# A 2048-wide layer pair in float32: inputs split in quarters between the first weight pieces, and the memory's norm and transpose placed among the column groups of the mixer's output projection

## The diff under test

Four things are done. (1) The two split classes take the input part by part, and four quarters of the input (4 of 16 chunks each) are split in turn with the first weight pieces in the RWKV projection, in the mixer's output projection and in the second layer's input projection. (2) In the MLP the block that split the input is gone; its quarters are split ahead of the first four weight pieces inside the main block, and GpSimd's clearing waits for the fourth low piece. (3) The memory's norm and transpose leave the cross attention: ScalarE squares and sums it after the first column group's pieces, TensorE turns all 16 chunks by transposes (before, 10 by transposes and 6 by products), in three portions after groups 0, 1 and 2, and VectorE scales them to `mem_t` during groups 1, 2 and 3. (4) The loops over groups in `mixer_out` and the last turn of two loops of `rwkv_project` are written out.

```diff
@@ -281,15 +281,14 @@
         unit = self.first + 2 * (x // 4) + half
         return self.k.ring[:, unit % SLOTS, :, x % 4 * P:(x % 4 + 1) * P]
 
-    def input_high(self, act, u):
-        for n in range(2):
-            act.activation(self.u_hi[:, 8 * n:8 * n + 8], u[:, 8 * n:8 * n + 8, :], ACT.Copy).then_inc(self.k.act_sem, 1)
-
-    def input_low(self, dve, u):
-        for n in range(2):
-            dve.wait_ge(self.k.act_sem, self.k.act_n + n + 1)
-            dve.tensor_tensor(self.u_lo[:, 8 * n:8 * n + 8], u[:, 8 * n:8 * n + 8, :],
-                              self.u_hi[:, 8 * n:8 * n + 8].bitcast(F32), ALU.subtract)
+    def input_high(self, act, u, n, chunks=8):
+        own = slice(chunks * n, chunks * n + chunks)
+        act.activation(self.u_hi[:, own], u[:, own, :], ACT.Copy).then_inc(self.k.act_sem, 1)
+
+    def input_low(self, dve, u, n, chunks=8):
+        own = slice(chunks * n, chunks * n + chunks)
+        dve.wait_ge(self.k.act_sem, self.k.act_n + n + 1)
+        dve.tensor_tensor(self.u_lo[:, own], u[:, own, :], self.u_hi[:, own].bitcast(F32), ALU.subtract)
 
     def high(self, act, x, halves, turn=None):
         k, at = self.k, self.at
@@ -347,15 +346,27 @@
         row = 2 * p % UNIT_KC
         return self.k.ring[:, unit % SLOTS, row:row + 2, :].rearrange("p c n -> p (c n)")
 
-    def input_high(self, act, x):
-        for n in range(2):
-            act.activation(self.x_hi[:, 8 * n:8 * n + 8], x[:, 8 * n:8 * n + 8, :], ACT.Copy).then_inc(self.k.act_sem, 1)
-
-    def input_low(self, dve, x):
-        for n in range(2):
-            dve.wait_ge(self.k.act_sem, self.k.act_n + n + 1)
-            dve.tensor_tensor(self.x_lo[:, 8 * n:8 * n + 8], x[:, 8 * n:8 * n + 8, :],
-                              self.x_hi[:, 8 * n:8 * n + 8].bitcast(F32), ALU.subtract)
+    def input_high(self, act, x, n):
+        act.activation(self.x_hi[:, 4 * n:4 * n + 4], x[:, 4 * n:4 * n + 4, :], ACT.Copy).then_inc(self.k.act_sem, 1)
+
+    def input_low(self, dve, x, n):
+        dve.wait_ge(self.k.act_sem, self.k.act_n + n + 1)
+        dve.tensor_tensor(self.x_lo[:, 4 * n:4 * n + 4], x[:, 4 * n:4 * n + 4, :],
+                          self.x_hi[:, 4 * n:4 * n + 4].bitcast(F32), ALU.subtract)
+
+    def first_high(self, act, x):
+
+        for n in range(4):
+            self.input_high(act, x, n)
+            if n < 2:
+                self.high(act, 0, (2 * n, 2 * n + 1))
+        self.high(act, 0, range(4, 8))
+
+    def first_low(self, dve, x, half):
+
+        for n in (2 * half, 2 * half + 1):
+            self.input_low(dve, x, n)
+            self.low(dve, 0, (2 * n, 2 * n + 1))
 
     def high(self, act, g, pieces, turn=None):
         k, at, n = self.k, self.at, self.PIECES
...
@@ -1166,16 +1179,24 @@
 
         @block.scalar
         def _(act):
-            tiles.input_high(act, u)
-            with act.Fori(0, 3) as i:
-                for m in range(8):
+            for half in range(2):
+                for n in (2 * half, 2 * half + 1):
+                    tiles.input_high(act, u, n, 4)
+                tiles.high(act, 0, (half,))
+            with act.Fori(0, 2) as i:
+                for m in range(1, 9):
                     tiles.high(act, m, (0, 1), turn=i)
+            for m in range(17, 24):
+                tiles.high(act, m, (0, 1))
 
         @block.vector
         def _(dve):
             s.eng = dve
 
-            tiles.input_low(dve, u)
+            for half in range(2):
+                for n in (2 * half, 2 * half + 1):
+                    tiles.input_low(dve, u, n, 4)
+                tiles.low(dve, 0, (half,))
             s.step(dve.tensor_scalar(k.one_less_mu[:], cols_of(k, "mu"), -1.0, 1.0, ALU.mult, ALU.add))
             s.step(dve.tensor_scalar(k.one_less_ka[:], cols_of(k, "k_a"), -1.0, 1.0, ALU.mult, ALU.add))
             s.settle()
@@ -1184,7 +1205,6 @@
                 s.step(dve.tensor_scalar(now, ps[:, 0:T], less, None, ALU.mult))
                 s.settle()
                 dve.scalar_tensor_tensor(later, ps[:, 0:T - 1], mu, later, ALU.mult, ALU.add).then_inc(k.ft_free, 1)
-            tiles.low(dve, 0, (0, 1))
             with dve.Fori(0, 2) as i:
                 s.loop(i, 8)
                 for m in range(8):
...
@@ -1555,9 +1575,15 @@
     return [(first + c // per_unit, (c % per_unit) * rows_per_chunk, at_col) for c in range(chunks)]
 
 
-def mixer_out(nc, k, rows, mixed, x):
-
-    first, t0 = rows.first, k.tt
+def mixer_out(nc, k, rows, mixed, x, mem, mem_t, mem_in):
+
+    first, t0, u = rows.first, k.tt, k.norm_uses
+    k.norm_uses += 1
+    diag, turned = 9 * u, 9 * u + 1
+    factors, ready = mem_t[:, KC - 1, :], bank(k, 3)[:, 0:T]
+
+    def pair(b):
+        return bank(k, b % 3)
     with nc.Block(no_gpsimd_drain=True) as block:
         @block.sync
         def _(sp):
@@ -1568,16 +1594,39 @@
 
         @block.tensor
         def _(pe):
-            with pe.Fori(0, 2) as i:
-                for g in range(2):
-                    rows.group(pe, g, turn=i)
+            def turn(pairs):
+                for b in pairs:
+                    if b >= 3:
+                        pe.wait_ge(k.norm_diag, diag + 4 + b - 2)
+                    for c in (2 * b, 2 * b + 1):
+                        for t in range(TT):
+                            at = c % 2 * T + t * P
+                            mm = pe.transpose(pair(b)[:, at:at + P], mem[:, t, c * P:(c + 1) * P], const(k, "ident"))
+                    mm.then_inc(k.norm_mm, 1)
+            rows.group(pe, 0)
+            pe.wait_ge(k.norm_diag, diag + 3)
+            for t in range(TT):
+                mm = pe.matmul(ready[:, t * P:(t + 1) * P], const(k, "ones"), k.diag[:, t, :], start=True, stop=True)
+            mm.then_inc(k.norm_mm, 1)
+            turn(range(3))
+            rows.group(pe, 1)
+            turn(range(3, 6))
+            rows.group(pe, 2)
+            turn(range(6, 8))
+            rows.group(pe, 3)
 
         @block.scalar
         def _(act):
-            rows.input_high(act, mixed)
-            with act.Fori(0, 2) as i:
-                for g in range(2):
-                    rows.high(act, g, range(8), turn=i)
+            rows.first_high(act, mixed)
+            for t in range(TT):
+                act.wait_ge(mem_in[t], 16)
+                act.activation(mem_t[:, 8 * t:8 * t + 8, :].rearrange("p a b -> p (a b)"), mem[:, t, :], ACT.Square,
+                               accum_out=k.ssq[:, t:t + 1]).then_inc(k.norm_ssq, 1)
+            act.wait_ge(k.norm_ssq, 2 * u + 2)
+            act.activation(k.rms[:, 0:TT], k.ssq[:, 0:TT], ACT.Sqrt, bias=k.eps[:, 0:1], scale=1.0 / D)\
+               .then_inc(k.norm_rms, 1)
+            for g in range(1, 4):
+                rows.high(act, g, range(8))
 
         @block.vector
         def _(dve):
@@ -1586,18 +1635,38 @@
                     dve.wait_ge(k.tt_done, t0 + 2 * g + t + 1)
                     at = x[:, t, g * COLS:(g + 1) * COLS]
                     dve.tensor_tensor(at, at, bank(k, 4 + (t0 + 2 * g + t) % 4), ALU.add).then_inc(k.tt_free, 1)
-            rows.input_low(dve, mixed)
-            for g in range(4):
+            def take(pairs):
+                for b in pairs:
+                    dve.wait_ge(k.norm_mm, turned + b + 1)
+                    for c in (2 * b, 2 * b + 1):
+                        ins = dve.scalar_tensor_tensor(mem_t[:, c, :], pair(b)[:, c % 2 * T:c % 2 * T + T], col(k, "mem_norm", c),
+                                                       factors, ALU.mult, ALU.mult)
+                    if b < 5:
+                        ins.then_inc(k.norm_diag, 1)
+            for half in range(2):
+                rows.first_low(dve, mixed, half)
+            dve.wait_ge(k.norm_rms, u + 1)
+            dve.reciprocal(k.rstd[:, 0:TT], k.rms[:, 0:TT]).then_inc(k.norm_diag, 1)
+            dve.wait_ge(k.norm_diag, diag + 1)
+            for t in range(TT):
+                dve.tensor_scalar(k.diag[:, t, :], const(k, "ident"), k.rstd[:, t:t + 1], None, ALU.mult)\
+                   .then_inc(k.norm_diag, 1)
+            for g in range(1, 4):
                 rows.low(dve, g, range(4))
-                if g:
-                    add(g - 1)
+                add(g - 1)
+                if g == 1:
+                    dve.wait_ge(k.norm_mm, turned)
+                    dve.tensor_copy(factors, ready).then_inc(k.norm_diag, 1)
                 rows.low(dve, g, range(4, 8))
+                if g == 1:
+                    dve.wait_ge(k.norm_diag, diag + 4)
+                take(range(3 * g - 3, min(3 * g, 8)))
             add(3)
-    k.act_n += 2
+    k.act_n += 4
     rows.end(4)
 
 
-def cross_attention(nc, k, x, scope_sb, mem, h_t, mem_t, mem_in):
+def cross_attention(nc, k, x, scope_sb, h_t, mem_t):
 
 
 
...
@@ -2065,17 +2133,10 @@
 
 
 def mlp(nc, k, f, mod, x, u, u_hi, u_lo):
-    with nc.Block(no_gpsimd_drain=True) as block:
-        @block.scalar
-        def _(act):
```

(62 more changed lines are left out.)

## The program it belongs to

```python
u = rmsnorm(h, mix_norm_w[l])
p = u @ w_in[l]                                             # 2048 x (4112 + 3328)
o_dn = deltanet_group(p[..., :DN_COLS], ...)
o_rw = rwkv7_group(p[..., DN_COLS:], ...)
h = h + jnp.concatenate([o_dn, o_rw], axis=-1) @ w_out[l]   # 2048 x 2048
h = h + memory_cross_attention(rmsnorm(h, xa_norm_w[l]), rmsnorm(mem, mem_norm_w[l]),
                               xa_wq[l], xa_wk[l], xa_wv[l], xa_wo[l])
h = h + squared_relu_mlp(rmsnorm(h, ffn_norm_w[l]), ffn_w1[l], ffn_w2[l])   # hidden 8192
...
h = rms_norm(x, norm1_g[l]) * (1.0 + scale1) + shift1       # second layer
proj = h @ w_in[l]                                          # 2048 x 2560
...
```

## The kernel as it stood

| What | Value |
|---|---|
| Time, median of 3 runs (range) | 2546.53 us (2545.34 to 2548.73) |
| The profiled execution's own time | 2547.53 us |
| Its span in the trace | 2545.9 us |
| TensorE matmuls busy | 2268.4 us, 89% of the span |
| VectorE busy | 1335.5 us, 52% |
| ScalarE busy | 789.8 us, 31% |
| Granted TensorE clock, mean of the span | 0.922 of full speed |
| RWKV projection, 312.0 to 452.9 us | TensorE busy 140.85 of 140.9 us, VectorE 78.25 us, granted clock 0.98 |
| Mixer's output projection, 713.8 to 802.3 us | TensorE busy 88.5 of 88.5 us, VectorE 41.34 us, granted clock 0.98 |
| MLP, 970.5 to 1692 us | TensorE busy 720.34 of 721.5 us, VectorE 588.84 us, granted clock 0.99 |
| Memory's norm on TensorE: 4 matmuls that spread the factors; the last 12 of its 32 tiles, as products | 0.85 us; 4.37 us |

### Its profile

The page is one execution under the profiler, slowest core; times in us unless marked ns, Lnnn a source line. Parts: engine busy times, 40 slices in busy tenths (PEclk is TensorE's granted clock), DMA queues, the critical chain, the costliest instruction groups (busy, mean ns, idle before and its releaser), DMA issues. The chain is left out here.

```text
span 2545.9 us, 40044 instructions
## 1 busy us (share of the span) xinstructions
PE 2268.4 (89%) x17032; PEld 1829.4 (72%) x17032; DVE 1335.5 (52%) x1604; ACT 789.8 (31%) x917; POOL 18.6 (1%) x62
## 2 busy tenths in 40 slices
PE   7998799878889987999999999997979787888884
PEld 7998799677867657899999899985854443444441
DVE  4776655565453125888787988865552411111112
ACT  4444333311243024434343434335430211111110
POOL 0000000000000000000000000000000000000000
PEclk8999899877889998999999999998989788889987
DMA  5453035100044316888798888845420599999998
GB/s 207 180 198 133 2 132 198 58 2 1 2 184 179 133 59 250 334 332 321 283 356 321 323 323 325 341 152 205 187 98 33 233 419 426 427 423 427 422 428 330
DMA packets 67288, 597.51 MB, mean 235 GB/s; under 512 B 9518, under 2 KB 9774, under 8 KB 16686
## 3 DMA queue, kind: packets, MB, share of 16 engines
q1 hardware_dynamic: 56906, 572.15, 56.2%
q10 hardware_dynamic: 9216, 12.60, 1.4%
q0 software_dynamic: 1008, 10.49, 1.0%
HBM read 674.88 MB, written 14.68 MB: 271 GB/s over the span
## 5 line engine op out<-in xcount | busy, mean ns | idle before, releaser
L2052 ACT ACTIVATE ffn_w_hi<-ffn_raw 128x2048 fp32r<-128x2048 f32 x128 | 245.0, 1916 | 372.0 <-PE psum L2097 368.7
L2059 DVE TENSOR_TENSOR ffn_w_lo<-ffn_raw,ffn_w_hi 128x2048 fp32r<-128x2048 f32 x128 | 292.6, 2289 | 90.7 <-ACT ffn_w_hi L2052 90.7
L2095 PE MATMUL psum<-u_hi,ffn_w_hi 128*128 128x256 f32 x1024 | 293.9, 287 | 15.0 <-DVE ffn_w_lo L2059 13.9
L2096 PE MATMUL psum<-u_lo,ffn_w_hi 128*128 128x256 f32 x1024 | 293.3, 286 | 0.0
L2097 PE MATMUL psum<-u_hi,ffn_w_lo 128*128 128x256 f32 x1024 | 293.3, 286 | 0.0
L2921 PE MATMUL psum<-moe_raw,moe_x_t 128*32 128x512 f32 x1536 | 217.8, 700 | 70.5 <-DMA moe_raw<-in_moe 62.9
L614 DVE SCALAR_TENSOR_TENSOR shared<-mod_raw,c_silu,shared 128x2048 f32<-128x2048 f32 x96 | 225.3, 2347 | 0.0
L2095 PEld LDWEIGHTS psum<-u_hi,ffn_w_hi 128*128 128x128 f32 x1024 | 200.2, 196 | 15.8 <-DVE ffn_w_lo L2059 14.1
L2096 PEld LDWEIGHTS psum<-u_lo,ffn_w_hi 128*128 128x128 f32 x1024 | 200.0, 195 | 0.4
L2097 PEld LDWEIGHTS psum<-u_hi,ffn_w_lo 128*128 128x128 f32 x1024 | 200.1, 195 | 0.0
L2096 PE MATMUL psum<-ffn_w_lo,ffn_hid_hi 128*128 128x512 f32 x512 | 199.4, 389 | 0.0
(11 more groups left out here) (605 smaller groups left out, 4339.7 us busy)
## 6 DMA issues: line engine op xcount, KB each, us to landing
moe_raw<-in_moe SPq DMA_DIRECT2D x96, 2048.0 KB, 16.8
ffn_raw<-in_ffn SPq DMA_DIRECT2D x128, 1024.0 KB, 5.2
ring<-in_stream SPq DMA_DIRECT2D x59, 2048.0 KB, 12.1
mod_raw<-in_mod SPq DMA_DIRECT2D x96, 1024.0 KB, 7.4
moe_raw<-in_moe POOLq DMA_DIRECT2D x48, 2048.0 KB
expert_rows<-moe_stage ACTq DMA_DIRECT2D x192, 64.0 KB, 8.6
x<-in_x SPq DMA_DIRECT2D x2, 1024.0 KB, 5.9
u<-in_mem SPq DMA_DIRECT2D x2, 1024.0 KB, 15.6
```

What stands on the lines that cost most here:

```text
L2052: act.activation(self.w_hi[:, number % self.HIGHS], self.raw[:, number % self.RAWS], ACT.Copy)\
L2059: dve.tensor_tensor(self.w_lo[:, number % self.LOWS], self.raw[:, number % self.RAWS], self.w_hi[:, number % self.HIGHS].bitcast(F32), ALU ...
L2095: pe.matmul(out, lhs[0], rhs[0], start=start, stop=False)
L2096: pe.matmul(out, lhs[0], rhs[1], start=False, stop=False)
```

## Measured

The kernel now needs 1.0% less time.

| | Before | After |
|---|---|---|
| Time, median (range) | 2547.38 us (2545.34 to 2548.73, 4 runs) | 2520.73 us (2516.57 to 2523.93, 4 runs) |
| The profiled execution's span | 2545.9 us | 2519.7 us |
| Granted TensorE clock, mean of the span | 0.922 | 0.925 |
| TensorE matmuls busy | 2268.4 us | 2263.4 us |

The ratio is 0.9895, with a 95% interval of 0.9881 to 0.991: 26.65 us less by the medians, 26.2 us by the spans. The forecast was 2521.5 us in a range of 2514 to 2530.

A forecast was written before the change was run, and what follows sets the result against it. TensorE was taken to bound the long products, with waits for ScalarE and VectorE chains between them. Gains of 4.3 + 4.3 + 3.4 + 7.4 + 6.5 = 25.9 us gave 2520.6 us, put at 2521.5, range 2514 to 2530.

The forecast's parts named there:

- The starts of the projections: Output projection and second layer's projection: first weight piece comes 4.3 us sooner in each; RWKV projection, waiting for two quarters, 3.4 us.
- Later quarters fit beside TensorE: Input quarters behind the first pieces: TensorE needs about 5.5 us for two pieces where VectorE needs 3.5.
- the small reserve kept for waits in the first pieces: Predicted time put at 2521.5 us over the terms' 2520.6, as some sooner starts may be lost to waits.
- The MLP's start: Front of the MLP: the whole input split, a table load and a barrier leave it, 7.4 us.
- The memory's norm: Between output projection and first key product: 11.2 us gap goes, 4.7 us of TensorE work comes in, gain 6.5 us.
- The rival through the clock: Three long stretches: granted clock falls from 0.98 to 0.94, 40 us more, about 2561 us; slower given 0.03.

## Looking back

### Why the prediction was right, and the parts of it that were not

**The main cause.** Four starts of products, at which TensorE stood idle while ScalarE and VectorE worked, have become shorter by 3.27, 4.03, 7.48 and 4.13 us. The block of the memory's norm, 13.1 us between the projection and the key product in which TensorE was busy for 7.5, is gone, and its work beside the projection costs less: 6.73 us net. That is 25.6 of the 26.2 us between the spans of the two profiled executions. All else took 0.6 us less in sum, and that it is so little is partly luck: the work ahead of the RWKV projection, in which nothing was changed, took 1.8 us more, and the MLP behind its start 2.1 us less, through the granted clock (below). So is the closeness of the total, 2520.7 us where the forecast's terms add up to 2520.6: the four runs of the changed kernel lie between 2516.6 and 2523.9 us. The starts and the gap, which repeat within 0.1 us from trace to trace wherever the code around them is the same, are the real test of the forecast.

**The starts of the projections** (forecast: one quarter ahead of the first weight piece instead of the whole input, 4.3 us each in two of them, 3.4 us in the one with two quarters ahead). Right in mechanism and, within 0.3 us, in size. But the working gives a quarter 1.15 us, so three are 3.45 and two are 2.3, and it has no row for the 0.85 and 1.1 us above that. The runs fill them in. With quarters kept but all four put ahead of the weights, these starts took 6.9 to 7.0 us instead of 3.6 to 4.6, and the kernel 2528.8 us instead of 2520.7. So the order is worth 3.40 us at the output projection and 2.27 at the RWKV projection, and smaller parts, with which VectorE can begin 1.09 us behind ScalarE instead of 1.94, make up the rest (0.63 us net at the output projection; 1.00 at the RWKV projection, where two small VectorE instructions left the front as well). Cutting costs VectorE about 0.07 us a part: the input takes it 4.42 us in one pass, 4.49 in two halves and 4.63 in four quarters one behind the other. The Trainium skill, VectorE: DVE Perf Modes, section on the TRN2 errata, gives (N + 151) / 0.96 ns for a float32 `tensor_tensor` add; for 1024, 2048 and 4096 elements the estimate by that formula is 1224, 2291 and 4424 ns. The subtractions here agree, with 1218, 2289 and 4424 ns. The Trainium skill, Perfetto Trace Analysis, Optimizing Scalar/DVE Operations, says that smaller instructions may finish work sooner where these two engines aren't full but make others wait. The starts here agree: smaller parts alone gave 0.63 us at one of them.

**Later quarters fit beside TensorE** (forecast: 5.5 us of products for two pieces against 3.5 us of VectorE). Right: the small reserve kept for waits in the first pieces, 0.9 us in the predicted time, was not needed. The RWKV stretch took 140.9 us in both traces. In the output projection, with the norm put back into its own block, the stretch took 89.26 us with quarters where it had taken 88.86 with halves, both with TensorE busy throughout; the 0.4 us go with a granted clock of 0.75 instead of 0.80 in its first 10 us.

**The MLP's start** (forecast: 7.4 us, because the whole split, a table load and a barrier leave the front). The size was right, 7.48 us, though the forecast shows no working for it, and one named reason was wrong: ScalarE's table load (1.28 us) ran beside VectorE's 4.42 us pass and was never on the path. The 7.48 us are 2.85 for the order, as the run with all quarters ahead of the first piece showed (8.08 us against 5.23), 2.35 for the two engines overlapping in quarters, and 2.29 in which VectorE waited for the barrier and for the first weight copy behind it. The table load was put on the path though VectorE was busy beside it; it must be asked which engine ended the wait.

**The memory's norm** (forecast: 11.2 us of gap go, 4.7 us of TensorE work come in, 6.5 net). The gap was right: 11.23 us less between the projection's last product and the first key product. The projection grew by 4.50 us, which looks like the 4.7, but this is two things. The inserted matmuls widen the spacing of the products around them by about 4.0 us, less than their busy time; the other 0.5 us is the granted clock in the projection's first 10 us, 0.74 instead of 0.80, which the forecast did not have. So the price of the added work was 0.7 us too high, and luck made up most of it. The move alone in the kernel before gave 94.9 us from first product to first key product against 102.2, and 2537.8 us in all, ratio 0.9966 (0.9955 to 0.9978); the granted clock in the first 10 us was 0.81 there, and the projection grew by 3.94 us. With the norm put back into its own block in the changed kernel that stretch was 7.1 us longer, 102.6 us against 95.5. So at like clocks the move is worth 7.1 to 7.3 us, and 6.73 between before and after. TensorE was busy without a break in the projection, so its share of the norm is paid in full; the squares on ScalarE and the scaling on VectorE cost nothing there. TensorE's share is also smaller than it was: 6 of the 16 chunks used to be turned by 24 products, 4.37 us, and are turned by 12 transposes now. What that would have been worth in the old block no run shows.

**The rival through the clock** (forecast as the strongest way to a slower kernel: the long stretches fall from 0.98 to 0.94). It did not come at that size. These stretches show 0.98, 0.97 and 0.99 in the kernel after, against 0.98, 0.98 and 0.99. But the clock did move the time by microseconds, both ways: about 0.5 us against the change in the output projection, and 2.1 us for it in the MLP, from first product to last. There TensorE drops to the lower level though it is busy without a break. In each trace the MLP has four groups of 32 products of one column each, and with three of the four comes such a drop, towards the group's end or just behind it. The second group in the timeline of the kernel before, and a window of the same trace with the drop that came with it (window, length, busy us of PE, PEld, DVE, ACT and POOL, granted clock, DMA share, GB/s):

```profile
1226.98 4.73 PE L623 MATMUL psum<-consts,shared 128*128 128x1 f32 x32
```

```profile
1229.20:1236.00 6.80, 6.80 (x34) 6.80 (x34) 6.19 (x5) 0.18 (x1) 1.80 (x1) 0.51 0.95 367
```

The drops took 3.4, 6.8 and 3.4 us before and 3.4 us each after. Of the six traces (before, after and the four experiments), the three whose MLP splits its whole input first took 741.6 to 741.8 us from first to last product, and the three with quarters in turn 738.9 to 739.6. Whether the order of the input does this, or only shifts where the groups fall, no run shows; that the main cause above does not need it is shown by the starts themselves.

### What to carry to other kernels

At the start of a product, list what each feeding engine does before the first product can run, and put there only what that product reads: here three quarters of the input split moved behind the first weight piece, for 3.4 us at a start. Work of several engines that stood in a block of its own cost its whole length here; put beside a stretch that TensorE bounds, it cost TensorE's own share alone (about 4 us against a gap of 11.2), as the other engines had room. Price that share by how far it moves the starts of the products around it, not by busy time. When pricing a gap, walk back from its end through what each engine waited for: a row inside the gap need not be on its path, as the table load wasn't.

### What the runs showed of the hardware

The same work took 4.6 us more or less between executions, in a stretch that the two kernels share. Windows of the stretch between the RWKV projection and the output projection, of the kernel after and then of the changed kernel with all four quarters of the MLP's input ahead of its first weight piece (columns: window, length, busy us of each engine, granted clock, DMA share, GB/s):

```profile
451.50:703.97 252.47, 203.92 (x2883) 185.89 (x2881) 134.77 (x230) 55.81 (x95) 0.00 (x0) 0.79 0.05 17
```

```profile
450.80:698.70 247.90, 198.99 (x2883) 180.94 (x2881) 134.68 (x230) 55.81 (x95) 0.00 (x0) 0.81 0.05 18
```

The instructions are the same in number, VectorE and ScalarE are busy for the same time, and TensorE's busy time is 4.9 us shorter at a granted clock of 0.81 instead of 0.79. That is as much as one start is worth here. These 4.6 us are the largest part of why that kernel's profiled span, 2517.9 us, is below the changed kernel's 2519.7 though the start of its MLP takes 2.85 us longer, and why parts of this size are better read from stage lengths than from total times. The Trainium skill, TensorE: Matmul & The Clock Gate, What's actually happening, has the engine's clock at either 1.2 or 2.4 GHz by how busy it has been; a mean of 0.79 is in keeping with this, a stretch with many pauses that runs partly at the lower level. Why it fell otherwise in one execution was not tried.

After the change TensorE still resumed at the lower level: at the MLP's start the products follow each other every 0.21 us at first (granted clock 0.50 in the first 5 us), where they do so every 0.12 us at the full clock (1.00 in the next 5). The pause of 6.9 us instead of 13.9 did not spare it that. Behind the shortest pause, 1.73 us ahead of the key products, they ran at their usual pace from the first on (14 in 3.26 us, all 128 in 27.87, granted clock 1.00). The transposes among the products left the clock as it was: 1.00 from 731 to 734 us.
